# Moving the softmax denominators' matmuls ahead of the next scores in attention steps that carry a joined mLSTM visit

## What was changed

In steps of kind "both" (from T = 4 on, one step of three, 161 in all) `count(T)` goes into TensorE's queue right behind `weigh(T)` and ahead of `scores(2T+4)`. In all other steps it stays behind `scores(2T+4)`. No operation is added or removed, and no wait is changed.

```diff
                     for T in range(NS):
                         scores(2 * T + 3)
                         weigh(T)
+                        heavy = T >= T0 and fill_at(T)[0] == "both"
+                        if heavy:
+                            count(T)
                         scores(2 * T + 4)
-                        count(T)
+                        if not heavy:
+                            count(T)
                         if T >= T0 - 1:
                             kind, I = fill_at(T)
                             if kind == "both":
```

## The program it belongs to

```python
s = jnp.einsum('bkgqd,bksd->bkgqs', q_blk, kt).astype(jnp.float32) * scale
p = jax.nn.softmax(s, axis=-1).astype(vt.dtype)
return jnp.einsum('bkgqs,bksd->bkgqd', p, vt)
...
h_fw = mlstm_chunkwise(qh, kh, vh, i_fw, jax.nn.log_sigmoid(f_fw))
h_bw = flip(mlstm_chunkwise(flip(qh), flip(kh), flip(vh), flip(i_bw), flip(jax.nn.log_sigmoid(f_bw))))
```

## Where the time went without the edit

| | |
|---|---|
| median of 3 runs | 2583.03 us (2579.25 to 2589.24) |
| profiled execution | 2587.61 us, span of its slowest core 2586.0 us |
| TensorE busy, whole span | 2412.7 us (93%) |
| ScalarE busy, whole span | 1372.7 us (53%) |
| 900 to 1000 us (stage 2) | TensorE 96.37 us, ScalarE 94.84 us busy, granted clock 1.00 |
| 1300 to 1400 us (stage 2) | TensorE 95.27 us, ScalarE 99.42 us busy, granted clock 1.00 |
| 1600 to 1700 us (feed-forward) | TensorE 100.00 us, ScalarE 20.13 us busy |

### Its profile

One profiled execution on the slowest core, in us unless ns is written; L12 is line 12 of the kernel. 1 busy time (PEld: TensorE's weight loads), 2 busy tenths in 40 slices (PEclk: granted clock), 3 DMA queues, 4 the chain that ended last, 5 costly groups with the idle time before them and its releaser, 6 DMA issues.

```text
span 2586.0 us, 45350 instructions; the slowest of 8 cores (2569.7 to 2586.0 us)
## 1 busy us (share of the span) xinstructions
PE 2412.7 (93%) x14870; PEld 1022.8 (40%) x14870; DVE 1045.1 (40%) x1957; ACT 1372.7 (53%) x1739; POOL 484.9 (19%) x754
## 2 busy tenths in 40 slices
PE   3799999899999999989999959999999999999996
PEld 1354444322333333333333224444444444444443
DVE  1666665211255555555444321514142424242422
ACT  1244554699999999989999921212121212121210
POOL 1223332101233342333322110101010101010100
PEclk8899999999999999999999989999999999999998
DMA  9443341413564563444332175252526252625251
GB/s 188 93 113 76 90 103 43 115 32 59 77 108 85 96 93 85 61 99 91 68 67 43 28 145 179 82 171 89 172 88 173 88 173 87 174 86 174 86 146 41
DMA packets 153475, 262.87 MB, mean 102 GB/s; under 512 B 32480, under 2 KB 66528, under 8 KB 152032
## 3 DMA queue, kind: packets, MB, share of 16 engines
q1 hardware_dynamic: 135296, 205.30, 30.1%
q0 software_dynamic: 17952, 54.67, 12.0%
HBM read 251.21 MB, written 58.11 MB: 120 GB/s over the span
## 4 chain that ended last, share of the span: by engine, by line
PE 62%; ACT 23%; issue 6%; DMA 5%; DVE 2%; ACTq 1%; SPq 0%; POOL 0%; DVEq 0%; POOLq 0%
ACT s_PT L1070 22%; PE psall L1392 12%; PE psall L1416 12%; PE psall L1422 11%; PE psall L367 5%; PE psall L909 4%; PE psall L1371 4%; PE psall L925 3%; PE psall L385 2%; PE psall L374 2%; PE psall L937 2%; DMA s_win<-w_in 2%; PE psall L398 2%; DMA s_convb<-convbT 1%; PE psall L403 1%
## 5 line engine op out<-in xcount | busy, mean ns | idle before, releaser
L1070 ACT ACTIVATE s_PT<-psall 128x1024 bf16<-128x1024 f32 x1024 | 959.7, 1050 | 34.9 <-PE psall L909 26.2
L909 PE MATMUL psall<-s_q_t,s_KT 64*128 64x512 bf16 x2048 | 401.5, 384 | 51.5 <-ACT s_PT L1070 31.4
L1468 ACT ACTIVATE s_sg<-psall 128x512 f32<-128x512 f32 x176 | 104.9, 596 | 479.3 <-PE psall L1416 479.3
L1416 PE MATMUL psall<-s_KT,s_wgt 128*128 128x512 bf16 x1408 | 336.0, 382 | 10.9 <-DMA s_wgt<-wg_s 8.3
L1422 PE MATMUL psall<-s_KT,s_wut 128*128 128x512 bf16 x1408 | 333.5, 380 | 0.0
L925 PE MATMUL psall<-s_PT,s_Vaug 128*64 128x512 bf16 x2048 | 319.4, 392 | 1.4 <-DVE s_Osb L1106 0.5
L1392 PE MATMUL psall<-s_wdT,s_hid 128*128 128x512 bf16 x1408 | 309.8, 379 | 0.9 <-DVE s_hid L1537 0.9
L1537 DVE TENSOR_TENSOR s_hid<-s_sg,psall 128x512 bf16<-128x512 f32 x176 | 120.9, 687 | 465.9 <-PE psall L1422 465.9
L909 PEld LDWEIGHTS psall<-s_q_t,s_KT 64*128 64x128 bf16 x2048 | 115.3, 92 | 368.3 <-issue 346.0
L1416 PEld LDWEIGHTS psall<-s_KT,s_wgt 128*128 128x128 bf16 x1408 | 138.2, 98 | 179.2 <-issue 15.0
L937 PE MATMUL psall<-s_PT,s_ones_b 128*32 128x512 bf16 x2048 | 205.4, 390 | 3.2 <-issue 3.2
(11 more groups left out here) (172 smaller groups left out, 2539.9 us busy)
## 6 DMA issues: line engine op xcount, KB each, us to landing
s_wgt<-wg_s SPq DMA_DIRECT2D x176, 256.0 KB, 2.7
s_wut<-wu_s SPq DMA_DIRECT2D x176, 256.0 KB, 2.7
s_xt<-x SPq DMA_DIRECT2D x64, 512.0 KB, 8.4
s_xt<-w_ada POOLq DMA_DIRECT2D x32, 256.0 KB, 6.0
s_rb<-rec_s SPq DMA_DIRECT2D x64, 128.0 KB, 3.1
s_QK<-qk_s SPq DMA_DIRECT2D x32, 256.0 KB, 8.3
s_mb<-mix_s SPq DMA_DIRECT2D x8, 1024.0 KB, 7.5
out<-s_Osb POOLq DMA_DIRECT2D x16, 512.0 KB, 3.0
```

What stands on the lines that cost most here:

```text
L909: mm = pe.matmul(ps[2 * sl + e][:, :], KT[hp:hp + 64, kt * 128:(kt + 1) * 128], q_t[qb % 2][hp:hp + 64, pr, :], start=True, stop=True)
L1070: act.activation(out=PT[g % 6][:], in_=psall[:, sl * 1024:(sl + 1) * 1024], func=AF.Exp, scale=0.125).then_inc(act_exp, 1)
L1416: mm = pe.matmul(bg[:, :], wgt[n % 4][:, k * 128:(k + 1) * 128], h2T[:, k, :], start=(k == 0), stop=(k == 7))
L1468: act.activation(out=sg[n % 2][:], in_=ps[2 * (j % 2)][:, :], func=AF.Silu).then_inc(act_sg, 1)
```

## Timing with the edit

New time over old: 1.0062, so slower.

The changed kernel takes 2600.88 us against 2583.81 us (medians of five runs each). The ratio is 1.0062, 95% interval 1.0041 to 1.0083: slower by 11 to 21 us, 16 us by the ratio.

A forecast was written before the change was run, and what follows sets the result against it. ScalarE's exponentials were taken to set the pace, with TensorE nearly as full. A loss of 0.04 to 0.1 us in each of 161 steps, about 10 us, gave 2593 us, with 8 chances in 10 for 2580 to 2603 us.

The forecast's parts named there:

- Direction and mechanism: In "both" steps of the attention stage, later scores delay ScalarE's exponentials; kernel a little slower, most likely by under 0.5%.
- the lateness of scores: In "both" steps, how long after its exponential could start a pair of scores starts; second 0.32, third 0.21 us late.
- Each visit loses 0.04 to 0.1 us, about 10 us in all: On ScalarE, each of 161 "both" steps loses 0.04 to 0.1 us; total 6 to 16 us, about 10.
- ScalarE's pace of 0.937 us: In the attention stage, undisturbed exponentials take 0.937 us each, from 194 in 181.71 us.
- a reserve of 0.2 to 0.28 us: In "both" steps, the lateness of scores that ScalarE absorbs with hardly a stall, estimated at 0.2 to 0.28 us.
- the greatest lateness: In a "both" step, the largest delay of scores past their due time, growing from 0.21 to 0.32 us.
- Behind busy third steps: "Both" steps after a busy third step: scores about 0.45 us late, fitting 0.18 us stalls; counted like other visits.
- Most likely within half a per cent, 2593 us: Whole kernel: 2593 us predicted; chance 0.56 within 0.5%, 0.36 slower by more, 0.08 faster by more.
- the case held likeliest: Whole kernel: time within 0.5% of before, chance 0.56.
- Counting straight behind weighing could be cheap, or fill short waits: On TensorE in "both" steps, counting costs under 0.34 us or fills waits before second scores: not slower, about 2578 us.

## Review

### Why the prediction was right in its way and too small in its size

**The main cause.** With counting ahead of the second scores, TensorE lets 1.21 us pass between two starts of scores in every step with an mLSTM visit, while ScalarE finishes an exponential every 0.917 us when nothing holds it up. The short distance that follows gives nothing back, since the next scores must wait for ScalarE to empty their banks. In the old order the long distance was 1.16 us with seven matmuls in the visit, 1.10 with six and 0.92, like every other, with one. So three steps around an undisturbed visit now take 5.67 us whatever it holds, before 5.62 us with seven matmuls, 5.56 with six and 5.50 with one. Over all 161 visits the trace's medians give 16.6 us; the timed ratio of 1.0062 gives 16, between 11 and 21. With counting ahead only in the seven-matmul visits the ratio was 1.0029, with it ahead only in the others 1.0038, and in the trace the two parts (6.8 and 9.7 us) add up to the whole.

**Direction and mechanism: right.** The prediction said that nothing but the lateness of scores matters, that the first distance grows to 1.26 us (907.06 less 905.80) and becomes the longest, and that each visit loses a little on ScalarE. Measured: 1.21 us. With counting and weighing swapped, the long distance at a six-matmul visit was 1.32 us, and the kernel took 1.0101 times as long as before, though counting still stood ahead of the second scores. It is thus the length of the distance that costs, not counting's place as such. Over the quiet visits of the kernel before, the changed one and the swapped one, longest distances of 0.92, 1.04, 1.10, 1.16, 1.21, 1.32 and 1.38 us (medians) go with 5.50, 5.51, 5.56, 5.62, 5.67, 5.79 and 5.84 us for the three steps: what a distance has over about 1.04 us is lost, what it has below is not.

**Each visit loses 0.04 to 0.1 us, about 10 us in all: too small.** The mean by the trace is 16.6 / 161 = 0.10 us, the upper edge. A seven-matmul step was taken for all 161. The 32 visits with one matmul hardly stalled before (between 520 and 640 us, 131 exponentials went through without a stall that the trace marks) and lose the most: 0.17 us in each of 24 quiet ones, 4.1 us, against 0.05 us in each of 48 quiet ones with seven matmuls, 2.4 us. The 26 quiet ones with six lose 2.8 us, and the remaining 63, behind a busy third step, 7.3 us.

**ScalarE's pace of 0.937 us, a reserve of 0.2 to 0.28 us: wrong, and it hid a loss of the old order.** I took the pace from 194 exponentials in one piece and held it for ScalarE's own. At the true pace, 0.917 us from end to end, they need 177.9 us of the 181.71; the rest are small stalls at some 32 visits. The reserve is 1.04 - 0.917 = 0.12 us. In quiet seven-matmul steps the exponentials ended 0.917 us apart but for one interval at each visit, of 1.04 us before and 1.09 after: the old order stalled there too, by 0.12 us, where the prediction had almost nothing. The prediction had the greatest lateness grow by 0.11 us (with a first distance of 1.26 us, measured 1.21, and with the slow pace) and let the reserve swallow up to 0.07 of them. By the trace it grows by 0.05 us, and all of that is lost. The errors went opposite ways, and that the loss of a seven-matmul visit came out within 0.04 to 0.1 us was luck. With the counting left out in 141 visit steps, quiet steps took 5.50 us and the kernel 0.9955 of the time before, about 12 us less (7 to 16). By the medians 7.4 of 13.0 us are stalls of quiet visits that the old order had left.

The Trainium skill ("ScalarE: Activation LUTs", What ACT_TABLE_LOAD costs) gives an activation with immediate scale and bias 186 ns plus 0.833 ns an element, with neighbours overlapping by about 93 ns; for 1024 elements that is an estimate of 946 ns from start to start. This trace shows 1.02 us for one that runs alone and 0.904 to 0.917 us from start to start (0.917 from end to end). The measurement decides, and by the page's figure the pace of 0.937 us would have looked free of stalls as well.

**Behind busy third steps: right.** The prediction counted these visits like all others, at 0.04 to 0.1 us each. They lost 0.09 us: seven-matmul visits behind eight transposes went from 5.86 to 5.96 us, those behind a conditioning row from 7.03 to 7.12.

**Most likely within half a per cent, 2593 us: 8 us too low.** The time is inside the range of 2580 to 2603 us, but the case held likeliest was not the one that came. Against the kernel before, 10 us were forecast and 16 measured by the ratio. With a loss of 0.05 us at every visit it would have been 8 us; the larger losses of the quiet visits with one and six matmuls and of those behind busy steps make up the rest.

**Counting straight behind weighing could be cheap, or fill short waits: neither.** From the start of weighing to that of counting are 0.55 us and from there to the scores 0.33 us, close to the 0.59 and 0.34 us that the prediction put in. TensorE's idle time ahead of scores rose from 51.5 to 68.1 us.

**The profiled execution of before was not a typical one.** In the profiled executions the stage grew by only 11.0 us (mean of the cores), less than the 16.6 us of the medians. From exponential 512 to 640 that of before took 131.0 us (mean of the cores) and that of the changed kernel 127.2; over the rest of the stage the changed kernel lost 14.8 us. Between exponentials 605 and 623 each core of the kernel before had one interval of 3.2 to 11.0 us; in the longest, TensorE stood 8.66 us in the middle of counting and waited for nothing that the profile shows. In the changed kernel no interval there was over 5.8 us, and three cores had none over 2.4. The cores of the kernel before took 2578.7 us in the mean in that execution, and 2573.7 in 13 timed later; three executions of the changed kernel gave 2589.7, which is 16.0 us more.

**What stays open.** What causes these rare stalls wasn't looked into. With counting and weighing swapped the mean of the cores grew by 23 us (2597.1 against 2573.7) and the timed ratio says 19 to 34 us, but the medians explain only 16.8 us.

### What to carry to other kernels

Where one engine feeds another through two slots, look at each distance between the feeder's hand-overs, not at their sum or at the feeder's busy share: work moved from one distance to the next helps only while the longest becomes shorter, and what the short one saves is lost in a wait for the slot. Only where the feeder is late throughout, as behind the busy third steps, does the sum decide. Move work by what stands in each step: here the order would have to depend on the size of the visit, and even with seven matmuls it gained nothing. Take the pace of the fed engine from intervals between the ends of single instructions where it has work waiting: a mean over a long unbroken piece contains stalls too short to be marked (0.937 us here), and starts can come closer together than the work gets done (0.904 us against 0.917).

### What the runs showed of the hardware that was not expected

- Exponentials of 128x1024 start 0.904 us apart just after a stall and 0.917 us apart when nothing has held ScalarE up for long, while their records grow from 1.02 to 1.14 us; their ends are 0.917 us apart in both cases. A record's length is so no measure of the pace; the mean of the records was 1050 ns in the kernel before and 1037 ns in the slower one.
- A pair of scores matmuls, which use different halves of the rows, lets the next group start after 0.32 us, counting after 0.33 and weighing after 0.55 us. In the feed-forward, where TensorE works in one shape, 4111 matmuls of 512 columns start 0.216 us after the one before. If the parts of a group run side by side (two for scores, four for counting, twice two for weighing), each change of shape adds an estimated 0.10 to 0.12 us. Visit matmuls of 128 or 129 columns mostly follow each other at about 0.06 us, but the scores behind them come 0.15 us after the last (936.60 to 936.75 us in the changed kernel), 0.09 us more. The Trainium skill ("TensorEngine Tiling (Array Packing)", Key Properties) says that a change of tiling mode drains TensorE. The trace agrees so far as every such change shows a gap of this order; no run here separates the drain from other causes. The number of changes was the same in both orders.
- A semaphore raised one step late cost more than leaving the work out had gained: with counting left out in both, three steps around a quiet seven-matmul visit took 5.67 us while the next step's counting raised the semaphore, and 5.50 us when the visit step's second scores did (5.62 us in the kernel before).
